# VectorE's layer norms: the second half of the tokens two feature chunks at a time, the first half one at a time, with drains in every second step

## The chip, the cores and the metric

The kernel runs on one core of a Trainium2 chip. The metric is the time of one execution on the device in microseconds (us). A core has a matmul engine (TensorE, PE in the profile; PEld is its weight load), a vector engine (VectorE, DVE), an activation engine (ScalarE, ACT), GpSimd (POOL) and SyncE (SP), which issues the weights' DMAs. They meet at semaphores.

## What is computed

One inference step of a hybrid encoder of two layers, for 512 prompt tokens and 32 sample tokens (T = 544), 1024 features. Per layer:

```
x <- LN_0(alpha*x + 0.5*SwiGLU_1(x))
x <- LN_1(alpha*x + W_out(sum_i sigmoid(g_i) * P_i(branch_i(x))))
x <- LN_2(alpha*x + CrossAttn(x, memory K/V))
x <- LN_3(alpha*x + 0.5*SwiGLU_2(x))

def layer_norm(x, g, b):
    mu = mean(x); var = mean((x - mu)**2)
    return (x - mu) * rsqrt(var + EPS) * g + b
```

The layer norm is over the 1024 features of a token. There are eight of them. The change touches nothing but these.

## The kernel before

**Layout.** Features lie on the 128 partitions, in KC = 8 chunks; the 544 tokens are the free dimension, cut into two halves h = 0, 1 of TH = 272. `Y` holds x, chunk by chunk. All matmuls are float32 in two parts: `XH` is x rounded to fp32r by ScalarE, `XL` = `Y` - `XH` is the rest, made by VectorE; weights have `WH` and `WL` likewise. A product is three matmuls: WH with XH, WH with XL, WL with XH.

**Weights** come in chunks of 512 KB through five slots, in a fixed order of phases. Nothing of it changes.

**What a norm does (`layer_norm`, line 1789 on VectorE, line 1391 on ScalarE).** TensorE sums x and its squares over the features (by matmuls with ones; `norm_sums` and `norm_last`), first for h = 0, then for h = 1. ScalarE makes the mean (`MEAN`) and its square (semaphore `moments`), VectorE's `head(h)` makes the variance (`var`), ScalarE makes `RSTD` by Ln and Exp (`rstd`). Then for each chunk:
- VectorE `sub(h, c)`: Y = Y - MEAN, and `mul(h, c)`: Y = Y * RSTD (semaphore `ln_d`)
- ScalarE `chunk(h, c)`: XH = g * Y + b, then Y = g * Y + b, two operations (semaphore `y_fin`)
- VectorE `lo(h, c)`: XL = Y - XH, behind a wait for `y_fin` (semaphore `x_ready`)

VectorE takes the 16 (h, c) one by one. At step g it does a drain, mul of g, sub of g + 2 and lo of g - 1. Between these, in the first half, stand the end of the residual for h = 1 (g = 2, 3), two additions for the statistics (g = 3, 4), the low part of one weight chunk (g = 5), and `head(1)` at g = 6. `settle` is an increment of a semaphore that nobody waits for.

**Who reads it.** Behind each norm but the last TensorE runs `quad`, four output tiles at once (line 533): for the first half it goes through c = 0 to 7 as `x_ready` rises, 9 matmuls for a c below 4 (three tiles) and 12 from there on. Behind c = 3 it does the statistics' last sums for h = 1 (`between`). Tile 3's matmuls for c = 0 to 3 are made up for at c = 4. Then the second half: all four tiles for c = 0 to 4 (12 matmuls each), then two tiles and the other two for c = 5 to 7 (6 each). Its bank waits rest on `st_rd`, which `head` raises when it has read the sums.

The last norm (`last`) has nobody behind it but the output's DMAs; it works in pairs of chunks (`both`) already.

**Names in the profile.** `Y<-Y,LNT` on VectorE is a sub or a mul, `XL<-Y,XH` a lo, both at line 1768, the helper `tt`. Line 1771 is `stt`, the residual and the variance; line 1813 the clamp of the variance. On ScalarE everything is line 1257: `XH<-Y,SMALL` and `Y<-Y,SMALL` are the two affine operations of a chunk, `LNT<-LNT` Ln and Exp. TensorE's matmuls are at line 490.

Of the kernel before, what the change touches and what calls it, by code (L numbers as in the profile page):

```python
# [20 lines left out]
F32 = mybir.dt.float32  # L21
F32R = mybir.dt.float32r
U8 = mybir.dt.uint8
ALU = mybir.AluOpType
# [4 lines left out]
KC = D // 128  # L29
NP_, NS = 512, 32  # L30
T = NP_ + NS
# [122 lines left out]
def build(nc, io):  # L154
    with ExitStack() as ctx:
# [10 lines left out]
        XH = place("XH", KC * T + PAD, F32R)  # L166
# [147 lines left out]
        def hs(h):  # L314
            return slice(h * TH, (h + 1) * TH)

        def ch(c, h):
# [6 lines left out]
        w_used = [sem(f"w_used{s}") for s in range(SLOTS)]  # L324
        bank_free = [sem(f"bank_free{b}") for b in range(4)]
        names = ("const_in small_in x_in0 x_in1 x_in2 x_in3 x_hi x_ready mem_in mem_hi mem_ready "
                 "group_end h_ready ff_sum ff_hi ff_lo ff_mm ff_part ff_copy y_upd y_sq q_add sums_ok sums_hi stats_ready half_mm y_last sq_last pair_ok st_s st_q st_rd moments var rstd ln_d y_fin "
                 "caches_in gla_in pooled pool_mm pool_hi pool_lo kr_ready krp_ok krot_mm "
                 "rq_sq rq_mm rq_v rq_r ck_in latr_hi lat_ready tanh_r z_in z_mm z_abs z_l B_ok eb_ok kdE kd_sub kd_ok "
                 "kdt_mm kdt_ok ds_mm ds_rd sb_ok lv_e lv_x lv_E lv_mm lv_sel o_mm o_ok o_sq o_ms o_v o_r o_y o_hi o_lo "  # L330
# [6 lines left out]
        def settle(eng):  # L337

            eng.sem_inc(S["waited"], 1)
# [145 lines left out]
        def _(pe):  # L485
# [43 lines left out]
            def chunk_tiles(b, H, Lo, ks=range(KC)):  # L529
                ks = list(ks)  # L530
                return [(i, halves(b, H, Lo, k), i == 0, i == len(ks) - 1) for i, k in enumerate(ks)]

            def quad(l, name, n, H, Lo, between=None):

                j0 = CBASE[name]

                def high(i, h, c):
                    s = (j0 + i) % SLOTS
                    out, w = PS[:, 2 * i + h, 0:TH], WH[s][:, c * 128:(c + 1) * 128]
                    mm(out, w, H[:, ch(c, h)], c == 0, False)  # L540
                    mm(out, w, Lo[:, ch(c, h)], False, False)

                def low(i, h, c, then=None):
                    s = (j0 + i) % SLOTS
                    m = mm(PS[:, 2 * i + h, 0:TH], WL[s][:, c * 128:(c + 1) * 128], H[:, ch(c, h)], False, c == KC - 1)
                    if then is not None:
                        m.then_inc(then, 1)

                def one(i, h, c, then=None):
                    high(i, h, c)  # L550
                    low(i, h, c, then)

                if n == 0:

                    for i in range(4):
                        pe.wait_ge(*freed(l, i, name, 0))

                    def highs(i):
                        pe.wait_ge(hi_ready[i], 1)
                        for c in range(4):  # L560
                            pe.wait_ge(S["x_ready"], c + 1)
                            high(i, 0, c)

                    def lows(i):
                        pe.wait_ge(lo_ready[i], 1)
                        for c in range(4):
                            low(i, 0, c)
                    highs(0)
                    highs(1)
                    lows(0)  # L570
                    highs(2)
                    lows(1)
                    lows(2)
                    for c in range(4, KC):
                        pe.wait_ge(S["x_ready"], c + 1)
                        for i in (0, 1, 2):
                            one(i, 0, c)
                    pe.wait_ge(lo_ready[3], 1)
                    for c in range(KC):
                        one(3, 0, c)  # L580
                else:
                    for i in (0, 1, 2):
                        s, at_ = chunk_at(l, j0 + i)
                        pe.wait_ge(*freed(l, i, name, 0))
                        pe.wait_ge(lo_ready[s], at_ + 1)
                        if i == 2:
                            pe.wait_ge(S["st_rd"], 2 * n + 1)

                    s, at_ = chunk_at(l, j0 + 3)
                    for c in range(KC):  # L590
                        if c == 4:
                            pe.wait_ge(*freed(l, 3, name, 0))
                            pe.wait_ge(hi_ready[s], at_ + 1)
                            for k in range(4):
                                high(3, 0, k)
                        pe.wait_ge(S["x_ready"], 16 * n + c + 1)
                        for i in (0, 1, 2):
                            one(i, 0, c)
                        if c == 3 and between is not None:
                            between()  # L600
                        if c == 4:
                            pe.wait_ge(lo_ready[s], at_ + 1)
                            for k in range(4):
                                low(3, 0, k)
                        if c >= 4:
                            one(3, 0, c)
                pe.wait_ge(S["st_rd"], 2 * n + 2)

                for tiles, cs in ((range(4), range(TAILC)), ((0, 1), range(TAILC, KC)), ((2, 3), range(TAILC, KC))):
                    for c in cs:  # L610
                        pe.wait_ge(S["x_ready"], 16 * n + 8 + c + 1)
                        for i in tiles:
                            one(i, 1, c, w_used[(j0 + i) % SLOTS] if c == KC - 1 else None)
# [1152 lines left out]
        def _(ve):  # L1766
            def tt(out, a, b, op):
                return ve.tensor_tensor(out, a, b, op)  # L1768
# [20 lines left out]
            def layer_norm(l, i, scale, j0, j1):  # L1789


                n = 4 * l + i
# [13 lines left out]
                def head(h):  # L1806
                    ve.wait_ge(S["st_q"], 2 * n + h + 1)
                    ve.wait_ge(S["moments"], 2 * (2 * n + h) + 1)
                    settle(ve)
                    ve.drain()  # L1810
                    stt(RSTD[:, hs(h)], PS[:, 6 + h, 0:TH], 1.0 / D, YS[:, hs(h)], ALU.mult, ALU.subtract)
                    ve.drain()
                    ve.tensor_scalar(RSTD[:, hs(h)], RSTD[:, hs(h)], 0.0, EPS / ALPHA ** 2, ALU.max, ALU.add).then_inc(S["var"], 1)
                    ve.wait_ge(S["moments"], 2 * (2 * n + h) + 2)
                    settle(ve)
                    ve.drain().then_inc(S["st_rd"], 1)

                def sub(h, c):
                    y = Yf[:, ch(c, h)]
                    tt(y, y, MEAN[:, hs(h)], ALU.subtract)  # L1820
# [5 lines left out]
                def lo(h, c):  # L1826
                    ve.wait_ge(S["y_fin"], 16 * n + 8 * h + c + 1)
                    settle(ve)
                    tt(XL[:, ch(c, h)], Yf[:, ch(c, h)], XH[:, ch(c, h)].bitcast(F32), ALU.subtract).then_inc(S["x_ready"], 1)
# [46 lines left out]
                            ve.drain()  # L1876
                    return

                steps = [(h, c) for h in (0, 1) for c in range(KC)]
                for g in (0, 1):  # L1880
                    sub(*steps[g])
                for g, (h, c) in enumerate(steps):
                    if c == 0:
                        ve.wait_ge(S["rstd"], 2 * n + h + 1)
                        settle(ve)
                    ve.drain()
                    mul(h, c)
                    if g + 2 < 2 * KC and g != 6:
                        sub(*steps[g + 2])
                    if g and not last:  # L1890
                        lo(*steps[g - 1])
                    if g == 2:
                        residual_last(1, 0)
                    if g == 3:
                        residual_last(1, 1)
                        ve.drain()
                        tt(Y67[:, :], Yf[:, ch(6, 1)], Yf[:, ch(7, 1)], ALU.add).then_inc(S["pair_ok"], 1)
                    if g == 4:
                        ve.wait_ge(S["sq_last"], split(l, i, 1, 1))
                        settle(ve)  # L1900
                        tt(SQ[0][:, hs(1)], SQ[0][:, hs(1)], SQ[1][:, hs(1)], ALU.add).then_inc(S["pair_ok"], 1)
                    if g == 5 and not last:
                        l_, j_ = (l, j1 + 3) if j1 < CHUNKS else (l + 1, 3)
                        s, n_ = chunk_at(l_, j_)
                        ve.wait_ge(hi_ready[s], n_ + 1)
                        settle(ve)
                        tt(WL[s][:, :], WR[s][:, :], WH[s][:, :].bitcast(F32), ALU.subtract).then_inc(lo_ready[s], 1)
                    if g == 6:
                        head(1)
                        ve.drain()  # L1910
                        sub(*steps[8])
                if not last:
                    lo(1, KC - 1)

            ve.memset(XH[:, KC * T:].bitcast(F32), 0.0)
            ve.memset(XL[:, KC * T:].bitcast(F32), 0.0)
# [2 lines left out]
                ve.sem_inc(bank_free[b], 1)  # L1919
            ve.sem_inc(S["lv_sel"], 1)  # L1920
            ve.sem_inc(S["q_add"], 2)
            ve.sem_inc(S["st_rd"], 2)
            for i in range(16):
                for s in range(FIRST) if i == 4 else ():
                    ve.wait_ge(hi_ready[s], 1)
# [847 lines left out]
```

## Time and profile before

| | us |
|---|---|
| median of 3 runs | 2753.06 (2752.77 to 2753.49) |
| the profiled execution, whole | 2754.01 |
| its span, first to last instruction | 2752.2 |
| TensorE busy (matmul) | 2727.4 (99%) |
| VectorE busy | 1792.4 (65%) |
| ScalarE busy | 1172.8 (43%) |
| GpSimd busy | 523.8 (19%) |

The table says who is busy, not who is waited for. For that one reads the chain of waits, and the timeline of the engines around a norm. Matmuls overlap in the records: one is listed with 0.28 to 0.29 us, and the next starts 0.125 us behind it, so the distance of the starts tells whether TensorE waited. Times in the rows are us from the start of the span.

### The profile page before, as it was taken

To read this page: it belongs to the slowest core of one execution; us is meant where nothing else is said; L and a number is where in the kernel's file an instruction comes from. 1 tells how busy PE (TensorE), PEld (TensorE's weight loads), DVE (VectorE), ACT (ScalarE), POOL (GpSimd) and SP (SyncE) were. 2 spreads that over 40 slices of the span, in tenths; PEclk is the share of its full clock that TensorE was granted. 3 is DMA by queue.
4 is the path that set the end of the run, shared out by engine and by line. 5 is a ranking of instruction groups with operands and counts; after the bars stand their busy time and mean duration, and the time that the engine had idled before them with its cause. 6 is when DMAs were issued, how large, how long until landed. Compare 5 with 4: busy or idle time off the path is not lost.

```text
span 2752.2 us, 53787 instructions
## 1 busy us (share of the span) xinstructions
PE 2727.4 (99%) x21630; PEld 2636.6 (96%) x21630; DVE 1792.4 (65%) x2824; ACT 1172.8 (43%) x1840; POOL 523.8 (19%) x220
## 2 busy tenths in 40 slices
PE   8999999999999999999999999999999999999998
PEld 8999999799999899999999999987999998999998
DVE  6777765655446478777687776566554364777775
ACT  4344454522345363433454434544223453634344
POOL 0000024134372220000300001331443622100002
PEclk9999999999999999999999999999999999999999
DMA  4333322033362123333223333221233621233332
GB/s 156 102 99 93 100 81 94 26 92 93 93 214 78 43 86 96 90 101 95 89 92 98 95 95 98 81 86 40 85 94 93 214 70 50 83 99 93 93 101 71
DMA packets 75771, 257.94 MB, mean 94 GB/s; under 512 B 10704, under 2 KB 15696, under 8 KB 74256
## 3 DMA queue, kind: packets, MB, share of 16 engines
q1 hardware_dynamic: 68432, 240.66, 28.2%
q10 hardware_dynamic: 7104, 13.94, 1.4%
q8 instruction: 172, 2.82, 0.4%
q14 instruction: 63, 0.52, 0.1%
HBM read 246.70 MB, written 7.87 MB: 92 GB/s over the span
## 4 chain that ended last, share of the span: by engine, by line
PE 95%; DVE 2%; DVEq 1%; issue 1%; ACT 1%; ACTq 0%; DMA 0%; POOL 0%; PEldq 0%
PE PS L490 94%; PE PS L897 0%; DVE LNT L1768 0%; DVE O L1771 0%; DVEq L2500 0%; PE PS L1195 0%; DVE SC L2280 0%; DVEq L2292 0%; DVE P L2300 0%; ACT LNT L1257 0%; ACTq L1565 0%; DMA WR<-in_w 0%; DVEq L2089 0%; DVE Y L1768 0%; ACT P L1257 0%
## 5 line engine op out<-in xcount | busy, mean ns | idle before, releaser
L480 POOL TENSOR_TENSOR WL<-WR,WH 128x1024 fp32r<-128x1024 f32 x216 | 523.6, 2436 | 2189.0 <-ACT WH L1257 2189.0
L490 PE MATMUL PS<-XH,WH 128*128 128x272 f32 x2464 | 596.9, 292 | 7.5 <-DVE XL L1768 7.5
L490 PE MATMUL PS<-XL,WH 128*128 128x272 f32 x2464 | 587.9, 288 | 0.0
L1257 ACT ACTIVATE WH<-WR 128x1024 fp32r<-128x1024 f32 x450 | 464.4, 1051 | 197.0 <-DMA WR<-in_w 165.8
L490 PEld LDWEIGHTS PS<-XH,WH 128*128 128x128 f32 x2464 | 425.4, 189 | 13.9 <-issue 9.5
L490 PE MATMUL PS<-XH,WL 128*128 128x272 f32 x2464 | 426.8, 288 | 0.2 <-DVE WL L1768 0.2
L490 PEld LDWEIGHTS PS<-XL,WH 128*128 128x128 f32 x2464 | 426.1, 189 | 0.8 <-issue 0.5
L1257 ACT ACTIVATE LNT<-PS 128x272 f32<-128x272 f32 (+5 forms) x350 | 154.0, 450 | 574.2 <-PE PS L490 559.2
L490 PEld LDWEIGHTS PS<-XH,WL 128*128 128x128 f32 x2464 | 354.3, 188 | 0.7 <-DVE WL L1768 0.4
L490 PE MATMUL PS<-HH,WH 128*128 128x272 f32 x1408 | 298.4, 289 | 0.0
L490 PE MATMUL PS<-HL,WH 128*128 128x272 f32 x1408 | 297.3, 288 | 0.0
L1768 DVE TENSOR_TENSOR WL<-WR,WH 128x1024 fp32r<-128x1024 f32 x234 | 285.6, 1224 | 8.0 <-ACT WH L1257 1.3
L1768 DVE TENSOR_TENSOR LNT<-LNT,PS 128x272 f32<-128x272 f32 (+1 forms) x232 | 126.4, 545 | 191.1 <-PE PS L490 173.6
L490 PEld LDWEIGHTS PS<-HL,WH 128*128 128x128 f32 x1408 | 225.5, 188 | 0.2
L490 PEld LDWEIGHTS PS<-HH,WH 128*128 128x128 f32 x1408 | 224.8, 188 | 0.2
L1771 DVE SCALAR_TENSOR_TENSOR Y<-PS,Y 128x544 f32<-128x544 f32 (+1 forms) x176 | 117.9, 670 | 150.5 <-PE PS L490 149.4
L490 PE MATMUL PS<-HH,WL 128*128 128x272 f32 x1408 | 206.5, 288 | 0.0
L490 PEld LDWEIGHTS PS<-HH,WL 128*128 128x128 f32 x1408 | 188.2, 188 | 0.0
L1257 ACT ACTIVATE SH<-SR 128x1536 fp32r<-128x1536 f32 x72 | 107.3, 1490 | 103.5 <-DVE SR L1768 103.5
L490 PE MATMUL PS<-TX,WH 128*128 128x272 f32 x576 | 150.7, 289 | 0.3
L490 PE MATMUL PS<-TL,WH 128*128 128x272 f32 x576 | 150.2, 289 | 0.0
L490 PE MATMUL PS<-TX,SH 128*128 128x272 f32 x576 | 150.2, 288 | 0.0
(273 smaller groups left out, 4996.2 us busy)
## 6 DMA issues: line engine op xcount, KB each, us to landing
WR<-in_w SPq DMA_DIRECT2D x450, 512.0 KB, 3.7
MRAW<-in_mem ACTq DMA_DIRECT2D x2, 1024.0 KB, 4.9
MKs<-in_memk_in ACTq DMA_DIRECT2D x2, 1024.0 KB, 5.9
MVs<-in_memv_in ACTq DMA_DIRECT2D x2, 1024.0 KB, 8.9
out_mem_k<-MKp ACTq DMA_DIRECT2D x2, 1024.0 KB, 5.9
out_mem_v<-MVp ACTq DMA_DIRECT2D x2, 1024.0 KB, 8.4
out_y<-Y SPq DMA_DIRECT2D x3, 544.0 KB, 3.0
Y<-in_x ACTq DMA_DIRECT2D x2, 544.0 KB, 6.6
```

The costliest lines, as they stand in the source:

```text
L480: pool.tensor_tensor(WL[s][:, :], WR[s][:, :], WH[s][:, :].bitcast(F32), ALU.subtract).then_inc(lo_ready[s], 1)
L490: return pe.matmul(out, lhsT, rhs, start=start, stop=stop, skip_group_check=True)
L1257: return act.activation(out, in_, func, **kw)
L1768: return ve.tensor_tensor(out, a, b, op)
L1771: return ve.scalar_tensor_tensor(out, a, sc, b, op0, op1)
```

## The change

In `layer_norm` on VectorE, all norms but the last:
- the first half keeps its steps one chunk wide, with a drain in every second step only (g even)
- the drain ahead of the variance in `head` goes, and the one behind it that raised `st_rd`; TensorE waits for `moments` and `var` instead (`stats_read`)
- the second half works on two chunks in each operation (128 partitions x 2 x 272): sub, mul and lo (the new `low`), with a drain ahead of every second mul. `low` waits until ScalarE has finished both chunks
- the order around the turn: sub of the first pair stands right behind `head(1)`, at g = 6; `lo` of chunk 7 of the first half now stands ahead of the wait for `rstd` and of the first pair's mul, where it stood behind mul of chunk 0 and sub of chunk 2 of the second half.

The last norm changes by `head` alone. ScalarE's program is the same.

```diff
+            def stats_read(n, h):
+                pe.wait_ge(S["moments"], 2 * (2 * n + h) + 2)
+                pe.wait_ge(S["var"], 2 * n + h + 1)
...
                         if i == 2:
-                            pe.wait_ge(S["st_rd"], 2 * n + 1)
+                            stats_read(n - 1, 0)
...
-                pe.wait_ge(S["st_rd"], 2 * n + 2)
+                if n:
+                    stats_read(n - 1, 1)
...
                     ve.wait_ge(S["moments"], 2 * (2 * n + h) + 1)
                     settle(ve)
-                    ve.drain()
                     stt(RSTD[:, hs(h)], PS[:, 6 + h, 0:TH], 1.0 / D, YS[:, hs(h)], ALU.mult, ALU.subtract)
                     ve.drain()
                     ve.tensor_scalar(RSTD[:, hs(h)], RSTD[:, hs(h)], 0.0, EPS / ALPHA ** 2, ALU.max, ALU.add).then_inc(S["var"], 1)
                     ve.wait_ge(S["moments"], 2 * (2 * n + h) + 2)
                     settle(ve)
-                    ve.drain().then_inc(S["st_rd"], 1)
...
-                steps = [(h, c) for h in (0, 1) for c in range(KC)]
+                def low(h, c):
+                    ve.wait_ge(S["y_fin"], 16 * n + 8 * h + c + 2)
+                    settle(ve)
+                    x, xh = (b[:, 0:KC * T].rearrange("p (c t) -> p c t", c=KC)[:, c:c + 2, hs(h)] for b in (XL, XH))
+                    tt(x, Y[:, c:c + 2, hs(h)], xh.bitcast(F32), ALU.subtract).then_inc(S["x_ready"], 2)
+
+                steps = [(0, c) for c in range(KC)]
                 for g in (0, 1):
                     sub(*steps[g])
                 for g, (h, c) in enumerate(steps):
                     if c == 0:
-                        ve.wait_ge(S["rstd"], 2 * n + h + 1)
+                        ve.wait_ge(S["rstd"], 2 * n + 1)
                         settle(ve)
-                    ve.drain()
+                    if g % 2 == 0:
+                        ve.drain()
                     mul(h, c)
-                    if g + 2 < 2 * KC and g != 6:
+                    if g + 2 < KC:
                         sub(*steps[g + 2])
                     if g and not last:
                         lo(*steps[g - 1])
...
                     if g == 6:
                         head(1)
+                        both(1, 0, MEAN, ALU.subtract)
+                lo(0, KC - 1)
+                ve.wait_ge(S["rstd"], 2 * n + 2)
+                settle(ve)
+                for c in range(0, KC, 2):
+                    if c + 2 < KC:
+                        both(1, c + 2, MEAN, ALU.subtract)
+                    if c % 4 == 0:
                         ve.drain()
-                        sub(*steps[8])
-                if not last:
-                    lo(1, KC - 1)
+                    both(1, c, RSTD, ALU.mult).then_inc(S["ln_d"], 2)
+                    if c:
+                        low(1, c - 2)
+                low(1, KC - 2)
```

How the order changes, on VectorE, in the third norm (behind the cross-attention of the first layer), from `head(1)` to the first XL of the second half. A drain is no row of its own; a wait stands at the operation behind it. Before:

```order
L1771 SCALAR_TENSOR_TENSOR LNT<-PS,LNT 128x272 [waits st_q,moments]
L1813 TENSOR_SCALAR LNT<-LNT 128x272
L1768 TENSOR_TENSOR Y<-Y,LNT 128x272 [waits moments]
L1768 TENSOR_TENSOR Y<-Y,LNT 128x272 x2
L1768 TENSOR_TENSOR XL<-Y,XH 128x272 [waits y_fin]
L1768 TENSOR_TENSOR Y<-Y,LNT 128x272 [waits rstd]
L1768 TENSOR_TENSOR Y<-Y,LNT 128x272
L1768 TENSOR_TENSOR XL<-Y,XH 128x272 [waits y_fin]
L1768 TENSOR_TENSOR Y<-Y,LNT 128x272 x2
L1768 TENSOR_TENSOR XL<-Y,XH 128x272 [waits y_fin]
```

The first XL here is of chunk 6 of the first half, the second of chunk 7, the third of chunk 0 of the second half. The same place in the change:

```order
L1777 SCALAR_TENSOR_TENSOR LNT<-PS,LNT 128x272 [waits st_q,moments]
L1818 TENSOR_SCALAR LNT<-LNT 128x272
L1774 TENSOR_TENSOR Y<-Y,LNT 128x2x272 [waits moments]
L1774 TENSOR_TENSOR Y<-Y,LNT 128x272
L1774 TENSOR_TENSOR XL<-Y,XH 128x272 [waits y_fin] x2
L1774 TENSOR_TENSOR Y<-Y,LNT 128x2x272 [waits rstd]
L1774 TENSOR_TENSOR Y<-Y,LNT 128x2x272 x3
L1774 TENSOR_TENSOR XL<-Y,XH 128x2x272 [waits y_fin]
L1774 TENSOR_TENSOR Y<-Y,LNT 128x2x272 x2
L1774 TENSOR_TENSOR XL<-Y,XH 128x2x272 [waits y_fin]
```

Both XL of the first half (chunks 6 and 7) moved ahead of the wait for `rstd`, and four paired operations (sub of the second pair, mul of the first, sub of the third, mul of the second) stand ahead of the first paired XL.

On TensorE, in the quad of the same norm, where the second half of the tokens begins. Before:

```order
L490 MATMUL PS<-XH,WL_60 128x272
L490 MATMUL PS<-XH,WH_67 128x272 [waits x_ready,st_rd]
L490 MATMUL PS<-XL,WH_67 128x272
L490 MATMUL PS<-XH,WL_66 128x272
L490 MATMUL PS<-XH,WH_55 128x272
```

and in the change:

```order
L490 MATMUL PS<-XH,WL_60 128x272
L490 MATMUL PS<-XH,WH_67 128x272 [waits x_ready,var,moments]
L490 MATMUL PS<-XL,WH_67 128x272
L490 MATMUL PS<-XH,WL_66 128x272
L490 MATMUL PS<-XH,WH_55 128x272
```

The matmuls stand as they stood; the wait for `st_rd` became one for `var` and `moments`, and `x_ready` now rises by two at a time in the second half.

## Rows read from the trace of the kernel before

**Rows 1.** The page: its first line, and the chain of waits by engine.
```profile
span 2752.2 us, 53787 instructions
...
PE 95%; DVE 2%; DVEq 1%; issue 1%; ACT 1%; ACTq 0%; DMA 0%; POOL 0%; PEldq 0%
```

**Rows 2.** Waits of TensorE: us in total, times, longest.
```profile
PE PS L490 <- DVE XL L1768: 7.5, 1, 7.5
```

**Rows 3.** Timeline: start us, us, engine, line, op. TensorE, third norm.
```profile
1001.63 0.28 PE L490 MATMUL PS<-XH,WL 128*128 128x272 f32 x1
1001.81 0.39 PE L490 MATMUL PS<-XH,WH 128*128 128x272 f32 x1
1002.04 0.29 PE L490 MATMUL PS<-XL,WH 128*128 128x272 f32 x1
```

**Rows 4.** Timeline of TensorE: behind the sums, and where the second half begins.
```profile
1003.75 0.49 PE L490 MATMUL PS<-XH,WH 128*128 128x272 f32 x1
...
1011.35 0.29 PE L490 MATMUL PS<-XH,WL 128*128 128x272 f32 x1
1011.48 0.28 PE L490 MATMUL PS<-XH,WH 128*128 128x272 f32 x1
```

**Rows 5.** Timeline of VectorE, third norm.
```profile
1001.32 0.43 DVE L1768 TENSOR_TENSOR XL<-Y,XH 128x272 fp32r<-128x272 f32 x1
...
1004.58 0.44 DVE L1768 TENSOR_TENSOR Y<-Y,LNT 128x272 f32<-128x272 f32 x1
1004.94 0.43 DVE L1768 TENSOR_TENSOR XL<-Y,XH 128x272 fp32r<-128x272 f32 x1
1005.46 0.44 DVE L1771 SCALAR_TENSOR_TENSOR LNT<-PS,LNT 128x272 f32<-128x272 f32 x1
1005.98 0.30 DVE L1813 TENSOR_SCALAR LNT<-LNT 128x272 f32<-128x272 f32 x1
1006.47 1.31 DVE L1768 TENSOR_TENSOR Y<-Y,LNT 128x272 f32<-128x272 f32 x3 [0.18 <-issue]
...
1010.17 0.43 DVE L1768 TENSOR_TENSOR XL<-Y,XH 128x272 fp32r<-128x272 f32 x1
...
1018.44 0.44 DVE L1768 TENSOR_TENSOR XL<-Y,XH 128x272 fp32r<-128x272 f32 x1 [0.60 <-ACT Y L1257]
```

**Rows 6.** Timeline of ScalarE, third norm.
```profile
1005.05 0.61 ACT L1257 ACTIVATE XH<-Y,SMALL 128x272 fp32r<-128x272 f32 x1 [0.67 <-DVE Y L1768]
...
1006.32 0.94 ACT L1257 ACTIVATE LNT<-LNT 128x272 f32<-128x272 f32 x2
...
1016.65 0.60 ACT L1257 ACTIVATE Y<-Y,SMALL 128x272 f32<-128x272 f32 x1
1017.17 0.62 ACT L1257 ACTIVATE XH<-Y,SMALL 128x272 fp32r<-128x272 f32 x1
1017.69 0.60 ACT L1257 ACTIVATE Y<-Y,SMALL 128x272 f32<-128x272 f32 x1
```

**Rows 7.** Last norm: timeline of VectorE, then the chain.
```profile
2735.03 2.16 DVE L1768 TENSOR_TENSOR Y<-Y,LNT 128x544 f32<-128x544 f32 x3
...
2740.64 0.43 DVEq L1810
```

**Rows 8.** Timelines at the first inner norm and at the last one.
```profile
390.03 0.44 DVE L1768 TENSOR_TENSOR Y<-Y,LNT 128x272 f32<-128x272 f32 x1
...
397.10 0.29 PE L490 MATMUL PS<-XH,WH 128*128 128x272 f32 x1
...
2374.97 0.43 DVE L1768 TENSOR_TENSOR XL<-Y,XH 128x272 fp32r<-128x272 f32 x1
...
2376.29 0.28 PE L490 MATMUL PS<-XH,WH 128*128 128x272 f32 x1
```

**Rows 9.** Stretches of the start: us, busy (x instructions) of each engine, granted clock.
```profile
8.00:13.00 5.00, 5.00 (x24) 5.00 (x23) 4.33 (x7) 3.64 (x7) 0.00 (x0) 1.00 0.82 298
26.00:31.00 5.00, 5.00 (x43) 5.00 (x42) 0.00 (x0) 0.00 (x0) 0.00 (x0) 1.00 0.00 0
```

More of the change, by code:

```diff
@@ L326, in build @@
         names = ("const_in small_in x_in0 x_in1 x_in2 x_in3 x_hi x_ready mem_in mem_hi mem_ready "
-                 "group_end h_ready ff_sum ff_hi ff_lo ff_mm ff_part ff_copy y_upd y_sq q_add sums_ok sums_hi stats_ready half_mm y_last sq_last pair_ok st_s st_q st_rd moments var rstd ln_d y_fin "
+                 "group_end h_ready ff_sum ff_hi ff_lo ff_mm ff_part ff_copy y_upd y_sq q_add sums_ok sums_hi stats_ready half_mm y_last sq_last pair_ok st_s st_q moments var rstd ln_d y_fin "
                  "caches_in gla_in pooled pool_mm pool_hi pool_lo kr_ready krp_ok krot_mm "
@@ L1921, in _ @@
             ve.sem_inc(S["q_add"], 2)
-            ve.sem_inc(S["st_rd"], 2)
             for i in range(16):
```

## The prediction

> **What bounds the kernel now.** I read the page's head and its chain of waits first [rows 1]: TensorE is 95% of the chain that ended last. Then the list of who waited for whom, for TensorE [rows 2]: its one long wait for VectorE is 7.5 us, which is the start of the run; no wait at a norm is listed. So the seven inner norms (after each of them a quad of weight chunks reads the new features) are hidden behind TensorE today, but it has to be seen by how much. Only the end of the last norm lies bare behind the last matmul.
>
> The norm at 1000 us is the pattern; I call its quad the typical one. In the timeline of TensorE at the quad's fourth feature chunk [rows 3] the matmuls start 0.125 us apart except at 1001.81 and 1002.04: two gaps, 0.41 us where 0.25 is due. TensorE waited there 0.16 us for XL of chunk 3. At the place where the second half of the tokens begins, the matmuls start at 1011.35 and 1011.48, the usual 0.13 apart [rows 4]: no wait. I place the first matmul of the second half at 1011.48: behind the four sums of the statistics, the last of which is followed at 1003.75, come 8 + 9 + 4 + 3 + 36 = 60 matmuls of the first half, 7.5 us at 0.125, and the first of them stretches to 0.3. The XL that this matmul needs, that of chunk 0 of the second half, is the VectorE row that starts at 1010.17 and takes 0.43 [rows 5]: ready at 1010.60. **The cover is 0.88 us.** This is the number that decides the case.
>
> **The first half, part by part.** A step of VectorE is mul, sub, low and a drain. Without a drain one 272 wide operation starts 0.36 after the one before (1004.58 to 1004.94); with one it starts 0.52 after (1004.94 to 1005.46) [rows 5]. A drain is worth 0.16 to 0.17. Four go from the first half's steps (g = 1, 3, 5, 7; that of g = 1 gains nothing, since its low waits for ScalarE anyway). Up to mul of chunk 6 the drains of g = 3 and 5 count: mul at 1004.58 - 0.33 = 1004.25. The low of chunk 3 (at 1001.32, ready at 1001.75 [rows 5]) comes 0.16 earlier, so that the small wait of [rows 3] goes. That brings TensorE 0.16 sooner to the second half, and is worth something only if nothing waits there.
>
> [...]
>
> **The statistics of the second half (head).** Its two drains go, the one behind it too, and the pair's sub takes the place of one sub. The low of chunk 5 starts at 1004.25 + 0.36 = 1004.61, the variance at 1004.97 (no drain), the clamp at 1005.49 (its drain stays) and ends at 1005.79. The paired sub may start 0.22 (the clamp's 0.30 less the usual 0.08) to 0.49 (as today, 1005.98 to 1006.47) after the clamp; I take 0.22: 1005.71. A pair operation, 128x544, takes 0.72; the one that follows starts 0.64 later without a drain, and 0.80 with one: the last norm, which works in pairs today, does sub, drain, mul in a row of three with 2.16 in all, 0.64 + 0.80 + 0.72 [rows 7]. So mul of chunk 7 starts at 1006.35 and ends at 1006.79. TensorE's own waits, on the moments and the variance instead of on the drain's semaphore, come due before it asks; they cost nothing.
>
> **The turn from the first half to the second: the new serial stretch.** Here the order of operations changes, and this is the term that matters. Today mul of chunk 0 of the second half runs before low of chunk 7. In the change low of chunk 7 stands first on VectorE, and it waits for both affine operations of ScalarE on chunk 7. Queued behind that wait are the sub of the second pair and the mul of the first, and behind them ScalarE and then TensorE. Step by step, from ScalarE's rows [rows 6]:
> ScalarE starts on chunk 6 at 1004.72 (0.03 after mul has ended at 1004.69, as today 1005.02 and 1005.05), its second operation 0.52 later, at 1005.24, then Ln and Exp (0.94 the two), from 1005.81 to 1006.75. Chunk 7 starts when mul of 7 has ended, 1006.83; its second operation starts 0.52 later and takes 0.60: done at 1007.95. Low follows the end of ScalarE's operation by 0.15 (1017.69 + 0.60, then low at 1018.44 [rows 5, 6]): 1008.10. Sub of the second pair 0.36 later, 1008.46; drain and mul of the first pair 0.80 later, 1009.26, ending at 1009.98. ScalarE has been idle from 1007.95 and begins 0.03 later, at 1010.01.
> **The pair itself:** low of the first pair waits for four ScalarE operations, not two: three starts 0.52 apart and one of 0.60 [rows 6], the rows from 1016.65,, 2.16 us, so 1012.17. Low starts 0.15 later and takes 0.72: XL of both chunks is ready at **1013.04**. Before, the first was ready at 1010.60. I have no row of a paired XL subtraction; bounds are the 0.72 of the paired Y rows and 0.80, two of 0.43 at 0.36 apart; I take 0.72.
>
> TensorE's matmul can start 0.05 behind (1001.75 to 1001.81, [rows 3, 5]), 1013.09; it was 1011.48. To this comes 0.11, since after a wait the second matmul follows 0.23 behind the first and not 0.125 [rows 3]. **The stall is 1.61 + 0.11 = 1.72 us.** The 0.16 saved at chunk 3 is swallowed by it.
>
> **Is the rest of the second half covered?** TensorE takes 12 matmuls, 1.5 us, per chunk, so it asks for the second pair at 1013.1 + 3.0 = 1016.1. ScalarE goes from pair to pair at 4 x 0.52 = 2.08: done at 1014.25, low at 1014.4 to 1015.1. Covered by 1.0 us, and each later pair by more, until TensorE goes through chunks in 0.75: the fourth pair is ready at 1019.3, asked for at 1021.3. So the fewer and wider operations of VectorE, 8 subs, 8 muls and 8 lows now 4 of each (4 x 3 x 0.08, 1.0 us less, as 2 x 0.36 = 0.72 against 0.64), lie beside ScalarE, which sets the pace, and bring nothing.
>
> **Seven norms.** The same cover is there at the last inner norm: low ends at 2375.40 and the matmul starts at 2376.29 [rows 8], 0.89. The five others between look the same to me in shape. The first norm differs: mul of chunk 6 at 390.03, matmul at 397.10. From mul of 6 to the pair being ready the chain above is 1013.04 - 1004.25 = 8.79; so 390.03 - 0.33 + 8.79 = 398.49, 0.05 more, stall 398.54 - 397.10 + 0.11 = 1.55. Sum: 6 x 1.72 + 1.55 = **11.9 us**. TensorE runs without a break behind each quad (95% of the chain), so nothing later gives this back.
>
> **The last norm** keeps its order and loses the drain ahead of the variance: in the chain that drain takes 0.43 [rows 7], most of which is the end of the pair's mul ahead of it. As above, a drain behind a pair is worth 0.80 - 0.64 = 0.16. I take 0.1, between that and 0.
>
> **Sum against the profiled execution:** 2754.0 (span 2752.2 and 1.8 around it) + 11.9 - 0.1 = 2765.8. The median of the runs shown, 2753.06, is 0.95 below that execution; against it 2753.1 + 11.8 = **2764.9**, +0.43%. The unknown starts (clamp to sub up to 0.27, XL pair up to 0.08, the odd late issue of 0.35 more that the first norm shows after its clamp) make up to 0.5 per norm upwards, 3.5 us; downwards the chain could be 0.3 shorter per norm (the waits of 0.15, ScalarE's start), 2 us. Own range 2762.5 to 2768.5.
>
> **Rivals.**
> A, **it isn't slower: the cover is enough.** The mechanism: the first pair comes before TensorE asks. The place is the start of the second half in each quad; it decides where the pair is ready by 1011.44, 1.6 us sooner than I have it. For it: the wider operations save VectorE 1.0 us per norm and the drains 0.5. Against it: ScalarE's four operations after an idle gap of 2 us are in the path, and no width on VectorE shortens them. Then only the small waits go, 7 x 0.16, and 0.1: 2751.8. The Trainium skill, "VectorE: DVE Perf Modes", section "The TRN2 errata — SBUF-src ops pay a fixed extra latency per instruction", speaks for this rival: it advises tiles of 512 elements and more, which pay the extra once. The trace agrees that a wide operation is the cheaper, by 0.08 per two narrow ones.
> B, **half the stall.** If the stall is 0.7 per norm or less, because TensorE comes later to the second half than I have placed it (a step of 0.5) or ScalarE takes up the pair sooner, 7 x 0.7 = 4.9: 2758.0, which a measurement of this kernel can't tell from no change (about 0.2%, 5.5 us).
> C, **drains gain nothing on VectorE** (the mechanism: the pipe is emptied ahead of each operation anyway). Mul of chunk 6 stays at 1004.58, the variance chain at its old place and mul of chunk 7 at 1007.1, 0.76 later than in my sum: 7 x 0.76 = 5.3 more, 2770.2. The rows speak against it. [...]
> D, **the stall slows the matmuls after it.** Early in the run TensorE does 24 matmuls in 5 us, against 43 later [rows 9]. If a 1.7 us gap brings this back for some 5 us each time, 7 x 5 x (1 - 24/43) = 15 more: 2780. No wait of before is long enough to tell.
>
> **Chances.** My forecast 0.75; A 0.06; B 0.07; C 0.06; D 0.02; a further wait in the second half of some quads 0.02 (up to 2772); a gain that I don't see 0.02. The range from 2759 to 2770 takes in the forecast's and most of B's upper and C's lower part. Faster by over 0.2% (below 2747.6): 0.02, since even A ends within. Within 0.2%, A and B: 0.13. Slower by over 0.2%, the forecast, C, D and the further wait: 0.85.
>
> **What would show it.** In the trace after: seven waits of TensorE for XL of VectorE of about 1.7 us each (first norm 1.5), 12 us in sum, at the first matmul of the second half, and none at chunk 3 of the first half. On ScalarE an idle gap of about 2 us after chunk 7's second operation. On VectorE low of chunk 7 ahead of the mul of the first pair, and the paired low 2.3 us behind ScalarE's start. It is wrong if TensorE shows no wait there, if the waits are at later pairs, or if ScalarE has no gap between chunk 7 and the first pair.

## The result: 0.49% slower, by a wait of TensorE at seven norms

The changed kernel takes **2767.14 us** (median of 6, 2764.45 to 2768.13), the kernel before 2752.89 us (6 runs). The ratio is 1.0049, 95% interval 1.0038 to 1.0059. The forecast was 2764.9, slower. Measured again beside other experiments it took 2765.23 us (4 runs), ratio 1.0043 (1.0026 to 1.0060). One execution of one experiment's kernel, the one with both causes undone, took 4664.06 us at a mean granted clock of 0.68 and is left out of its median.

The page after, its first line and the chain of waits, and what TensorE waited for most (us in total, times, longest):

```profile
span 2765.4 us, 53564 instructions
...
PE 91%; DVE 4%; ACT 2%; DVEq 2%; issue 1%; ACTq 0%; DMA 0%; PEldq 0%
```

```profile
PE PS L490 <- DVE XL L1774: 18.7, 8, 7.2
```

Against [rows 1] the span is 13.2 us longer and TensorE's share of the chain went from 95% to 91%. Against [rows 2] one wait for XL of 7.5 us became eight, 18.7 us: the start of the run and seven more.

The timeline of VectorE at the third norm, that of [rows 5], from mul of chunk 6 on (start, duration; in brackets how long the engine was idle before, and what ended the idle time):

```profile
1008.78 0.44 DVE L1774 TENSOR_TENSOR Y<-Y,LNT 128x272 f32<-128x272 f32 x1
...
1010.01 0.30 DVE L1818 TENSOR_SCALAR LNT<-LNT 128x272 f32<-128x272 f32 x1
1010.22 1.07 DVE L1774 TENSOR_TENSOR Y<-Y,LNT 128x544 f32<-128x544 f32 x2
...
1012.60 0.44 DVE L1774 TENSOR_TENSOR XL<-Y,XH 128x272 fp32r<-128x272 f32 x1 [0.95 <-ACT Y L1263]
1012.96 2.79 DVE L1774 TENSOR_TENSOR Y<-Y,LNT 128x544 f32<-128x544 f32 x4
1016.79 0.73 DVE L1774 TENSOR_TENSOR XL<-Y,XH 128x544 fp32r<-128x544 f32 x1 [1.04 <-ACT Y L1263]
```

The rows in order: mul of chunk 6, the clamp, the paired sub with mul of chunk 7, low of chunk 7 (1012.60), four paired operations, and the paired low of the first pair (1016.79). Both lows stand idle first, 0.95 and 1.04 us, for ScalarE. ScalarE there, as in [rows 6]:

```profile
1011.85 0.60 ACT L1263 ACTIVATE Y<-Y,SMALL 128x272 f32<-128x272 f32 x1
1014.51 0.62 ACT L1263 ACTIVATE XH<-Y,SMALL 128x272 fp32r<-128x272 f32 x1 [2.06 <-DVE Y L1774]
...
1016.04 0.60 ACT L1263 ACTIVATE Y<-Y,SMALL 128x272 f32<-128x272 f32 x1
```

The last operation on chunk 7 starts at 1011.85, ScalarE then has nothing for 2.1 us, and the first pair's four operations follow at 1014.51 to 1016.04. TensorE where the second half begins, as in [rows 4]:

```profile
1015.78 0.29 PE L490 MATMUL PS<-XH,WL 128*128 128x272 f32 x1
1017.66 0.37 PE L490 MATMUL PS<-XH,WH 128*128 128x272 f32 x1 [1.59 <-DVE XL L1774]
1017.87 0.29 PE L490 MATMUL PS<-XL,WH 128*128 128x272 f32 x1
```

Before, the first two of these matmuls stood 0.13 us apart. Now the second half's first stands 1.88 us behind the one before it.

### The profile page after: what moved, and what is told of

Same layout as the page of the kernel before. It is cut to its first block, busy times and chain, and to the rows that moved or that the text cites. A ratio compares the mean times of both kernels' runs of the same rounds, so it can differ in the third digit from the quotient of the medians.

```text
span 2765.4 us, 53564 instructions
## 1 busy us (share of the span) xinstructions
PE 2729.1 (99%) x21630; PEld 2638.1 (95%) x21630; DVE 1778.8 (64%) x2740; ACT 1167.7 (42%) x1840; POOL 524.6 (19%) x220
## 4 chain that ended last, share of the span: by engine, by line
PE 91%; DVE 4%; ACT 2%; DVEq 2%; issue 1%; ACTq 0%; DMA 0%; PEldq 0%
PE PS L490 90%; DVE Y L1774 1%; ACT Y L1263 1%; ACT XH L1263 1%; PE PS L903 1%; DVE XL L1774 1%; ACT LNT L1263 0%; DVE O L1777 0%; PE PS L1201 0%; DVEq L1929 0%; DVE WL L1774 0%; DVE Y L1777 0%; DVEq L2311 0%; DVE LNT L1777 0%; DVEq L1897 0%
## 5 line engine op out<-in xcount | busy, mean ns | idle before, releaser
L490 PE MATMUL PS<-XH,WH 128*128 128x272 f32 x2464 | 597.5, 292 | 18.8 <-DVE XL L1774 18.7
```

Source lines behind the costliest of these rows:

```text
L490: return pe.matmul(out, lhsT, rhs, start=start, stop=stop, skip_group_check=True)
```

## Experiments

What each leaves undone or adds is told at its diff. All kernels compute the reference in full. The kernel before is timed beside each.

**Only the order undone.** Low of chunk 7 stands behind the first pair's mul again, everything is still wide:

```diff
-                lo(0, KC - 1)
                 ve.wait_ge(S["rstd"], 2 * n + 2)
...
                     both(1, c, RSTD, ALU.mult).then_inc(S["ln_d"], 2)
+                    if c == 0:
+                        lo(0, KC - 1)
```

> The change with one thing undone: low of chunk 7 of the first half stands behind the first pair's mul again. All is still two chunks wide. If my theory holds (the serial stretch low 7, sub, mul, ScalarE, is about 1.4 us of the 1.7 us stall per norm), the first pair is ready 1.4 us sooner, TensorE waits 0.4 to 0.5 us per quad instead of 1.9, and the run takes about 2755 us. If the width alone (four ScalarE operations ahead of the paired low) were the cause, the time would stay near 2767. No fall of the granted clock is expected at so short a wait.

Measured: 2755.70 us (11 runs), beside 2753.26 before; ratio 1.0009 (1.0000 to 1.0018). VectorE and TensorE at the third norm:

```profile
1007.13 1.52 DVE L1774 TENSOR_TENSOR Y<-Y,LNT 128x544 f32<-128x544 f32 x2
1008.57 0.43 DVE L1774 TENSOR_TENSOR XL<-Y,XH 128x272 fp32r<-128x272 f32 x1
1010.96 0.72 DVE L1774 TENSOR_TENSOR XL<-Y,XH 128x544 fp32r<-128x544 f32 x1 [0.69 <-ACT Y L1263]
```

```profile
1011.35 0.29 PE L490 MATMUL PS<-XH,WL 128*128 128x272 f32 x1
1011.83 0.36 PE L490 MATMUL PS<-XH,WH 128*128 128x272 f32 x1 [0.20 <-DVE XL L1774]
```

Sub and mul stand ahead of low of chunk 7 (1008.57), and the paired low comes at 1010.96. TensorE's distance is 0.48 us where 1.88 stood. In the profiled executions (2765.4 and 2753.8) 11.6 us of the loss go with the place of one operation; 1.5 of them are a fall of TensorE's granted clock, told below, which doesn't come here. The width is not free, though: 0.35 us of wait is left.

**Only the paired low undone.** Order as in the change, XL of the second half one chunk at a time:

```diff
                     if c:
-                        low(1, c - 2)
-                low(1, KC - 2)
+                        lo(1, c - 2)
+                        lo(1, c - 1)
+                lo(1, KC - 2)
+                lo(1, KC - 1)
```

> The change with its paired low replaced by two single ones, each with its own wait; sub and mul stay paired, and low of chunk 7 stays ahead of them. Theory: the first XL is ready after two ScalarE operations instead of four and 0.3 us shorter itself, 1.3 us sooner, so TensorE waits about 0.5 us per quad and the run takes about 2755 us. If the order of low 7 alone were the cause, it would stay near 2767.

Measured: 2755.95 us (11 runs), ratio 1.0009 (1.0000 to 1.0018). Low of chunk 7, four paired operations, then the first XL alone:

```profile
1008.75 0.44 DVE L1774 TENSOR_TENSOR XL<-Y,XH 128x272 fp32r<-128x272 f32 x1 [0.95 <-ACT Y L1263]
1009.11 2.79 DVE L1774 TENSOR_TENSOR Y<-Y,LNT 128x544 f32<-128x544 f32 x4
1011.93 0.44 DVE L1774 TENSOR_TENSOR XL<-Y,XH 128x272 fp32r<-128x272 f32 x1
```

```profile
1011.90 0.29 PE L490 MATMUL PS<-XH,WL 128*128 128x272 f32 x1
1012.52 0.37 PE L490 MATMUL PS<-XH,WH 128*128 128x272 f32 x1 [0.33 <-DVE XL L1774]
```

Low of chunk 7 waits here as in the change, and still most of the loss is gone, since the first XL no longer waits for four operations of ScalarE. The distance is 0.62. So neither cause is alone in it: together they are late by 1.75 us at this norm, and either alone by 0.35 to 0.5. Each undone takes off about 1.3 to 1.4 us.

**Both undone.** The two edits above together; sub and mul stay paired.

> The change with both things undone, each of which alone left about 0.4 us of wait per quad: low of chunk 7 behind the first pair's mul, and the XL single; sub and mul stay paired in the whole second half. Theory: the two parts add up, XL of chunk 0 is ready 6.3 us behind mul of chunk 6, 0.8 us ahead of TensorE, and no wait at a norm is left: 2751.7 us, as the two kernels without pairs at the turn. If the parts didn't add (a common remainder, such as the paired mul), 0.2 to 0.4 us per quad would stay: 2753.5 to 2755.

Measured: 2752.42 us (median of 11), beside 2753.17 before; ratio 0.9996 (0.9987 to 1.0005). TensorE's waits for XL, and VectorE:

```profile
PE PS L490 <- DVE XL L1774: 7.6, 1, 7.6
```

```profile
1007.87 0.43 DVE L1774 TENSOR_TENSOR XL<-Y,XH 128x272 fp32r<-128x272 f32 x1
1008.22 1.35 DVE L1774 TENSOR_TENSOR Y<-Y,LNT 128x544 f32<-128x544 f32 x2
1009.49 0.44 DVE L1774 TENSOR_TENSOR XL<-Y,XH 128x272 fp32r<-128x272 f32 x1
```

Low of chunk 7, two paired operations, the single XL of chunk 0 at 1009.49: ready at 1009.93, 0.82 us ahead of the matmul that reads it (1010.75). So the two causes together moved the XL by 0.82 + 1.75 = 2.57 us against TensorE, about the sum of what each undone takes off. What is left of waits for XL is the start of the run. The paired sub and mul leave no remainder at the turn. The median is 0.7 above the 2751.7 expected, and its interval takes in both that and no change.

**The turn without pairs, the rest in pairs.** Mul of the first pair as two single operations ahead of low of chunk 7, its XL as two single ones:

```diff
-                lo(0, KC - 1)
                 ve.wait_ge(S["rstd"], 2 * n + 2)
                 settle(ve)
-                for c in range(0, KC, 2):
+                ve.drain()
+                mul(1, 0)
+                mul(1, 1)
+                both(1, 2, MEAN, ALU.subtract)
+                lo(0, KC - 1)
+                for c in range(2, KC, 2):
                     if c + 2 < KC:
                         both(1, c + 2, MEAN, ALU.subtract)
-                    if c % 4 == 0:
+                    if c % 4 == 2:
                         ve.drain()
                     both(1, c, RSTD, ALU.mult).then_inc(S["ln_d"], 2)
-                    if c:
+                    if c == 2:
+                        lo(1, 0)
+                        lo(1, 1)
+                    else:
                         low(1, c - 2)
```

> The change with both causes undone at the turn only: mul of the first pair as two single ones ahead of low of chunk 7, and its XL as two single ones; the other three pairs stay paired. Theory: XL of chunk 0 is ready 6.6 us behind mul of chunk 6, 0.5 us ahead of TensorE; no wait at a norm is left, 2751.6 us, 1.2 us below the kernel before. If wide operations themselves slowed something (ScalarE, or the later pairs), it would lie above 2753.

Measured: 2751.78 us (11 runs), 1.5 below the 2753.26 of the kernel before (33 runs); ratio 0.9995 (0.9986 to 1.0004), so not told from it.

```profile
PE PS L490 <- DVE XL L1774: 7.5, 1, 7.5
```

```profile
1007.22 1.43 DVE L1774 TENSOR_TENSOR Y<-Y,LNT 128x272 f32<-128x272 f32 x3
1008.57 0.43 DVE L1774 TENSOR_TENSOR XL<-Y,XH 128x272 fp32r<-128x272 f32 x1
...
1010.35 0.79 DVE L1774 TENSOR_TENSOR XL<-Y,XH 128x272 fp32r<-128x272 f32 x2
```

```profile
1011.31 0.29 PE L490 MATMUL PS<-XH,WL 128*128 128x272 f32 x1
1011.43 0.28 PE L490 MATMUL PS<-XH,WH 128*128 128x272 f32 x1
```

The two XL run from 1010.35 on, the first done 0.65 us ahead of TensorE's 1011.43, and TensorE goes on at its usual distance. The later pairs are wide and cost nothing: the place of the width decides.

**The kernel before with fewer drains.** One chunk at a time in both halves, a drain in every second step, none ahead of the variance; the one that raises `st_rd` stays:

```diff
                     settle(ve)
-                    ve.drain()
                     stt(RSTD[:, hs(h)], PS[:, 6 + h, 0:TH], 1.0 / D, YS[:, hs(h)], ALU.mult, ALU.subtract)
...
-                    ve.drain()
+                    if g % 2 == 0:
+                        ve.drain()
                     mul(h, c)
```

> The kernel before with only the drains thinned: one chunk per operation in both halves, a drain in every second step, none ahead of the variance. Theory: a drain is worth 0.16 us on VectorE, the small wait at chunk 3 of each first half goes, 7 x 0.16 and 0.1 at the end: 1.2 us less than before, 2751.7 us. If drains cost VectorE nothing, the time and the small waits stay as before, 2752.9.

Measured: 2751.77 us (11 runs) beside 2753.26; ratio 0.9995 (0.9986 to 1.0004).

```profile
PE PS L490 <- DVE XL L1768: 7.4, 1, 7.4
```

The median lies where it was expected, and the interval takes in no change. The trace shows what the time can't: with TensorE's starts compared one by one with those of the kernel before, the small wait at chunk 3 is gone in all seven quads, and with two more in the first two quads 1.6 us in sum. So of the change's parts the thinned drains are the harmless and perhaps useful one. The span of the profiled execution, 2750.9, is 1.3 below [rows 1].

**The drains put back into the change**, those of the first half's steps, of `head` and of the first pair's sub; the ones ahead of the second and the fourth pair's mul stay out:

```diff
-                    if g % 2 == 0:
-                        ve.drain()
+                    ve.drain()
                     mul(h, c)
```

and likewise the two in `head` and the one ahead of the first pair's sub.

> The change with all its drains put back. Theory, a drain is worth 0.16 us: mul of chunk 7 comes 0.76 us later in each norm, the stall grows by as much, 5.3 us in sum: about 2772.5 us, and more if the longer stall lets the clock fall more often. If drains gain nothing on VectorE it is the change's own time, about 2767.

Measured: 2779.34 us (4 runs), 14.1 above the change beside it (2765.23). More than expected. VectorE and TensorE at the third norm, then two stretches of 3.4 us, the one behind the second norm's stall and the one behind the first's (busy us and instructions of PE, PEld, DVE, ACT, POOL, then granted clock, DMA's share and GB/s):

```profile
1011.58 0.44 DVE L1774 TENSOR_TENSOR Y<-Y,LNT 128x272 f32<-128x272 f32 x1
...
1015.98 0.45 DVE L1774 TENSOR_TENSOR XL<-Y,XH 128x272 fp32r<-128x272 f32 x1 [0.95 <-ACT Y L1263]
```

```profile
1021.03 0.36 PE L490 MATMUL PS<-XH,WH 128*128 128x272 f32 x1 [2.37 <-DVE XL L1774]
```

```profile
878.80:882.20 3.40, 3.40 (x17) 3.40 (x16) 2.35 (x4) 3.08 (x7) 0.00 (x0) 0.50 0.00 0
398.90:402.30 3.40, 3.40 (x28) 3.40 (x29) 2.37 (x4) 3.08 (x7) 0.00 (x0) 1.00 0.02 5
```

From mul of chunk 6 to low of chunk 7 it is 4.40 us, 3.82 in the change, and the idle time of TensorE went from 1.59 (above) to 2.37. Over the seven norms the stalls grew by 0.48 to 0.82 us, 5.1 in sum, and the small waits at and ahead of chunk 3, which the change had shed, are 1.9 us longer (TensorE's starts compared one by one). The rest is the granted clock. In the stretch behind the second norm's stall it was 0.50, 1.2 GHz, with 17 matmuls where 28 run at 1.00 (2.4 GHz) behind the first norm's: 11 fewer, 11 x 0.125 = 1.4 us; compared start by start a fall costs 1.5. By the trace's clock this happened behind five of the seven stalls (not the first nor the sixth), against one in the change: 4 x 1.5 = 6.1. Together 13.1. TensorE's last matmul starts 12.3 us later than in the change; the 0.8 between lies outside the quads, most of it (0.6) ahead of the first norm.

**A longer stall, to see the clock.** Three, then six short memsets with a drain each, ahead of the first paired low (they write a part of the sums that nobody reads any more):

```diff
                     ve.wait_ge(S["y_fin"], 16 * n + 8 * h + c + 2)
                     settle(ve)
+                    for _ in range(3 if c == 0 else 0):
+                        ve.memset(YS[:, hs(0)], 0.0)
+                        ve.drain()
```

> The change with three short memsets, each with a drain, ahead of the paired low of the first pair: about 1 us later, so a stall of 2.8 us. By the stall alone 7 us more than the change's own stalls, about 2774. If the granted clock falls to half behind a longer stall, each fall adds about 1.5 us, up to 7 x 1.5: 2784.

> The same with six memsets: about 2 us later, a stall of 3.8 us. By the stall alone 2781; with a fall of the granted clock behind every stall, 1.5 us each or more, 2790 or above.

Measured: 2783.80 us and 2797.59 us (4 runs each), 18.6 and 32.4 above the change. Beyond the expectation for the stall alone in both. With six memsets the second norm's stall ends like this and is followed by these two stretches:

```profile
883.61 0.56 PE L490 MATMUL PS<-XH,WH 128*128 128x272 f32 x1 [4.24 <-DVE XL L1774]
```

```profile
883.70:887.10 3.40, 3.40 (x15) 3.40 (x16) 2.39 (x4) 2.17 (x5) 0.00 (x0) 0.50 0.00 0
887.10:890.50 3.40, 3.40 (x20) 3.40 (x19) 1.45 (x2) 2.93 (x5) 0.40 (x1) 0.61 0.00 0
```

Half clock for the whole first 3.4 us and for much of the next. With three memsets the clock fell behind four of seven stalls, twice for about double as long; with six behind all seven, three times for double as long. With three it did not fall behind the longest, that of the first norm:

```profile
400.04 0.36 PE L490 MATMUL PS<-XH,WH 128*128 128x272 f32 x1 [3.25 <-DVE XL L1774]
```

```profile
400.00:403.40 3.40, 3.36 (x27) 3.39 (x28) 2.53 (x4) 2.04 (x4) 0.00 (x0) 1.00 0.02 5
```

Stall and falls add up: the distance of TensorE's matmuls at the second norm, 1.85 us in the change, was 3.19 and 4.53, and over all seven the stalls grew by 9.3 and 18.6 us; 5 and 9 more stretches at half clock cost 6.7 and 12.3 by TensorE's starts. Sums 16.0 and 30.9; the profiled spans are 16.7 and 31.2 longer than that of the change beside them (2765.7).

**Fewer drains in the last norm**, on top of the split kernel:

```diff
-                            ve.drain()
+                            if c % 4 == 0:
+                                ve.drain()
```

> The kernel with the first pair split (which showed no wait at a norm) and, in the last norm, which lies bare at the end, a drain only ahead of every second mul. Theory: two drains of 0.16 us go from the end's chain, 0.3 us less in the stretch behind the last matmul; below what the whole time can tell (2751.5), to be read from the trace.

Measured: 2751.63 us (11 runs) beside 2753.17, ratio 0.9995 (0.9986 to 1.0004). Its median is that of the split kernel to 0.2 us. The last sums on TensorE, which the end of the run hangs on, in the change and here:

```profile
2752.76 1.08 PE L490 MATMUL PS<-LNT,CST 128*128 128x272 f32 x4
```

```profile
2736.46 1.08 PE L490 MATMUL PS<-LNT,CST 128*128 128x272 f32 x4
```

From them to the end of the span: 12.8 us before (2739.39 to 2752.2), 12.6 in the change (to 2765.4), 12.4 here (to 2748.9). The 0.2 is there, 0.1 less than expected, and the runs can't tell it.

**The change once more**, beside the kernel with the drains back and the two with memsets:

> The changed kernel once more, beside the next three. 2764.5 to 2768 us; the number of stretches at half clock behind a stalled quad differs from run to run (one in the first profile), each worth about 1.5 us.

Measured: 2765.23 us, 2764.83 to 2767.53. Its profiled execution, the longest of the four, has one stretch at half clock, behind the first norm's stall like that of the first measurement.

## Why the prediction was right

**The cover** (0.88 us) was read rightly, and that it would be overrun: the wait stands where it was put, at the first matmul of the second half, seven times.

**The serial stretch.** From mul of chunk 6 to the paired XL being ready I had 8.79 us; the rows above give 1016.79 + 0.73 - 1008.78 = 8.74. Each step holds: clamp to paired sub 0.21 (0.22 taken, not the 0.49 of before), ScalarE's gap 2.06 us (2.06 by the working), four operations, low 0.15 behind. The two experiments with one cause undone came out at 2755.7 and 2755.95, where 2755 stood.

**Drains are worth 0.16 us** on VectorE. The forecast took that from one pair of rows; putting them back lengthened six of the seven stalls by 0.63 to 0.82 and the first norm's by 0.48, where 0.76 stood. The rival by which drains gain nothing falls with that: by it this kernel would have equalled the change. On this the Trainium skill ("VectorE: DVE Perf Modes", section "The DRAIN you can't avoid") says that the next operation does not start until the pipeline is empty, and that this can't be skipped; read by that alone, the runs are against it: with no explicit drain between, an operation starts 0.36 us behind one that takes 0.44 [rows 5]. But the same section sends the reader on to an exception, by which an operation that nothing holds starts earlier, and with that exception the rows agree. Rival C is the rule without its exception.

**The small wait at chunk 3** went in six of the seven quads and grew by 0.11 in the other; in TensorE's starts, compared matmul by matmul with the kernel before, it gave back 0.16 to 0.21 us in each of the six. As forecast, the stall swallowed it.

**The rest of the second half** was covered; no later wait in a quad is listed.

**What was mis-sized: the clock, which the sum put at nothing.** The sum said 11.9 us less 0.1; the profiled execution has 13.2 more. The difference lies at the first norm: compared matmul by matmul with the kernel before, its quad lost 3.35 us where the forecast had 1.55, the other six 10.1 where it had 10.3. The first norm's stall:

```profile
396.52 0.29 PE L490 MATMUL PS<-XH,WL 128*128 128x272 f32 x1
398.71 0.42 PE L490 MATMUL PS<-XH,WH 128*128 128x272 f32 x1 [1.90 <-DVE XL L1774]
398.93 0.43 PE L490 MATMUL PS<-XL,WH 128*128 128x272 f32 x1
```

The distance is 2.19 us (the paired mul behind low 7 was issued 0.4 late there, the odd start that the forecast had in its range), and from there on sixteen matmuls stand 0.21 to 0.23 apart and not 0.125. The granted clock of that stretch, and of the one behind the second norm's stall:

```profile
398.90:402.30 3.40, 3.40 (x16) 3.40 (x16) 2.29 (x4) 3.08 (x7) 0.00 (x0) 0.50 0.02 5
877.60:881.00 3.40, 3.38 (x27) 3.40 (x28) 2.51 (x4) 3.08 (x8) 0.00 (x0) 1.00 0.00 0
```

16 matmuls against 27: 11 x 0.125 = 1.4 us, 1.5 start by start. This is rival D, to which I gave 0.02, with a price of 2.1 us a time. It was there in one quad of seven. The price was near, the chance was wrong: I took the forecast and D as exclusive, where D comes on top of any stall. D was argued from the slow matmuls early in the run, and that link isn't shown: [rows 9] list a granted clock of 1.00 there, and 0.50 is listed behind the stall.

That the median, 2767.14, still lies in my range is in part luck. The 3.5 us upwards were meant for late starts of VectorE at every norm; one came, of 0.4, and the fall of the clock used the room of the others.

Single executions of the change lie in two groups, five of 2764.45 to 2765.25 and five of 2767.12 to 2768.13. Both profiled ones are of the upper group and have one fall; no execution of the lower group was profiled, so that it has none is not shown. A fall would fill 1.5 of the 2.5 us between the groups, and the rest stays open.

The Trainium skill ("TensorE: Matmul & The Clock Gate", section "HAM oscillation — how this bites in real kernels") says that idle gaps between bursts of matmuls make the engine start at half rate again, each time anew; its example has waits of about 3 to 5 us. The rows agree that a gap can do it, one of 1.90 us here. That it does so each time is seen with six memsets alone: with three, an idle time of 3.25 us went without a fall.

The sum after the fact, by TensorE's starts: waits at the turn 12.6 us (distances less 0.125: 2.06 at the first norm, 1.70 to 1.90 at the others), 0.6 for the slower matmul behind each, 1.5 for the clock, less 1.0 for the waits at chunk 3, less 0.4 for two further small waits in the first two quads, and 0.2 less at the end: 13.1, against 13.2.

**Not settled.** Why the first norm's stall is the one behind which the clock falls in the change, while with the drains back it is spared and five others fall. The length of the stall doesn't decide it alone: a distance of 2.19 us had a fall, and one of 3.53 (the first norm with three memsets) had none. Whether the moment of the stall does was not tried. And whether the thinned drains make the kernel faster at all: four kernels without a wait at the norms all have medians below the kernel before, by 0.7 to 1.5 us, and every interval includes no change.

## What to carry to other kernels

When two narrow operations become one wide one, ask what the wide one now waits for, not what it saves: here four ScalarE operations stood ahead of the first result instead of two. Make the first item of a stretch narrow and the rest wide, and don't queue a waiting operation of the old stretch ahead of the first work of the new one. Each of the two cost 1.3 to 1.4 us per norm, and together they made an engine that had been ahead by 0.9 us late by 1.75. Where the engine that bounds the kernel is TensorE, price a stall above its own length: here by 0.1 us, and by 1.5 more where the clock fell.

## What the runs showed of the hardware

- The granted clock fell from 1.00 to 0.50 (2.4 to 1.2 GHz) behind waits of TensorE that were short: no fall at distances between matmuls of up to 0.9 us (14 stalls in two experiments), one of seven at 1.8 to 2.2 (the 2.2, in both profiled executions), five of seven at 2.7, four of seven at 3.2 to 3.5, seven of seven at 4.5 to 4.9. A fall cost 1.3 to 1.6 us, one of double length 2.3 to 2.8.
- An explicit drain costs VectorE 0.16 us between 272 wide float32 operations (starts 0.52 and 0.36 apart); a 544 wide one starts its follower after 0.64 us, two of 272 after 0.72.
- A wait of TensorE in the middle of a stream of matmuls costs 0.08 to 0.11 us more than the wait, since the matmul behind the first comes 0.20 to 0.23 us later and not 0.125.
